# A decoder layer with a streamed mixture of experts: lead of the doubled slots, filled waits in the first stage, and the last pair's weights in halves

## The edit

The order with the doubled slots ahead is kept for one turn more (pairs 2 to 7), and the mixed order and the order of use follow two pairs later; the products of p are done after pair 10 instead of after pair 8. In the first stage the first chunk of w_in is loaded as three pieces with a semaphore each. TensorE starts with ten transposes of the identity and no longer waits for all constants first; five more transposes of the identity stand at each of two places ahead of routing results. The second half of w_out is asked for by GpSimd, not by ScalarE. The product that counts members comes after the gathers. In the last pair, up slots 6 and 7 and down slots 10 and 11 are loaded as two 512 KB pieces each, in the order in which TensorE reads them, and the last step multiplies piece by piece.

```diff
-    LEAD_TURNS = 2
-    PLE_TURN = 4
+    LEAD_TURNS = 3
+    PLE_TURN = 5
+    WARM = 10
...
-                sp.dma_start(w_in_sb[:, k, :], t["w_in"][0, k * P:(k + 1) * P, :]).then_inc(win_in[k], 16)
+                if k:
+                    sp.dma_start(w_in_sb[:, k, :], t["w_in"][0, k * P:(k + 1) * P, :]).then_inc(win_in[k], 16)
+                else:
+                    for n in range(NQKV):
+                        sp.dma_start(w_in_sb[:, 0, n * 512:(n + 1) * 512],
+                                     t["w_in"][0, 0:P, n * 512:(n + 1) * 512]).then_inc(first_win_in[n], 16)
...
-            with sp.Fori(LEAD_TURNS + 1, PAIRS // 2 - 1) as turn:
+            with sp.Fori(LEAD_TURNS + 1, PAIRS // 2 - 2) as turn:
...
+            pair_loads(PAIRS - 2, PAIRS - 2, False, BY_USE)
+            pair_loads(PAIRS - 1, PAIRS - 1, True, BY_USE[:6])
...
+            def last_pieces(slots):
+                for k in range(2):
+                    for s in slots:
+                        sp.dma_start(*last_piece(s, k)).then_inc(last_in[s][k], 16)
+
+            sp.wait_ge(slots_read, RING * before_last)
+            last_pieces((6, 7))
+            for s in (8, 9):
+                sp.dma_start(place(s, True), expert_slot(PAIRS - 1, s)).then_inc(landed(s, True), 16)
+            last_pieces((10, 11))
...
+            pool.wait_ge(bias_in, 16)
+            for g in range(2):
+                small(*w_out_half(g, 1), wout_in[2 * g + 1])
...
-                pool.wait_ge(gather_mm, 2)
+                pool.wait_ge(row_ready, 1)
...
-            pe.wait_ge(consts, 6)
-            pe.wait_ge(pool_chain, 3)
+            pe.wait_ge(pool_chain, 2)
+            for n in range(WARM):
+                pe.transpose(bank[:, 0, (n % 4) * P:(n % 4 + 1) * P], ident[:, :], ident[:, :])
...
             x_transposes(1)
+            pe.wait_ge(consts, 6)
+            pe.wait_ge(pool_chain, 3)
...
+            def keep_busy(n):
+
+                for at in range(n):
+                    pe.transpose(bank[:, 2, at % 4 * P:(at % 4 + 1) * P], ident[:, :], ident[:, :])
+
+            keep_busy(5)
             pe.wait_ge(member_ready, 2)
             pe.matmul(bank[:, 7, 0:E], before[:, :], member[:, 1, :], start=False, stop=True).then_inc(rank_mm, 1)
-            for j in range(NT):
-                mm = pe.matmul(bank[:, 4, 0:E], ones[:, :], member[:, j, :], start=(j == 0), stop=(j == NT - 1))
-            mm.then_inc(rank_mm, 1)
+            keep_busy(5)
             pe.wait_ge(sel_ready, 1)
             pe.wait_ge(h_ready, 4)
             gather_first(1, 0)
+            gather_first(1, 1)
...
+            def last_down(turn, i):
...
+                w = [slot_of(10 + e, True) for e in range(2)]
+                for k in range(2):
+                    for e in range(2):
+                        pe.wait_ge(last_in[10 + e][k], 16)
+                    for n in range(2):
+                        for e in range(2):
+                            mm = pe.matmul(bank[e * SLOTS:(e + 1) * SLOTS, 6 + n, :],
+                                           actT[:, 2 + k, e * SLOTS:(e + 1) * SLOTS],
+                                           w[e][:, k, n * 512:(n + 1) * 512], start=False, stop=(k == 1))
...
-            actv.wait_ge(bias_in, 16)
-            for g in range(2):
-                actv.dma_start(*w_out_half(g, 1)).then_inc(wout_in[2 * g + 1], 16)
```

More of the change, by code:

```diff
@@ L200, in build_program @@
         win_in = [sem(f"win_in{k}") for k in range(KD)]
+        first_win_in = [sem(f"first_win_in{n}") for n in range(NQKV)]
         wout_in = [sem(f"wout_in{k}") for k in range(4)]
@@ L224, in build_program @@
         dve_step = sem("dve_step")
+        last_in = {s: [sem(f"last_in{s}{k}") for k in range(2)] for s in (6, 7, 10, 11)}
         slots_read, pair_asked, y0_mm = sem("slots_read"), sem("pair_asked"), sem("y0_mm")
@@ L264, in slot_of, with last_piece @@
             return place(s, odd).rearrange("p (k n) -> p k n", k=4 if s < 8 else 2)
+        def last_piece(s, k):
+            m = slice(k * 1024, (k + 1) * 1024)
+            return place(s, True)[:, m], expert_slot(PAIRS - 1, s)[:, m]
         def landed(s, odd):
@@ L362, in _ @@
                 with sp.Fori(0, more) as r:
-                    with sp.Fori(0, PAIRS // 2) as turn:
+                    pair_loads(r * PAIRS + (PAIRS - 1), PAIRS - 1, True, BY_USE[6:])
+                    with sp.Fori(0, PAIRS // 2 - 1) as turn:
                         pair_loads(r * PAIRS + turn * 2 + PAIRS, turn * 2, False)
                         pair_loads(r * PAIRS + turn * 2 + (PAIRS + 1), turn * 2 + 1, True)
+                    pair_loads(r * PAIRS + (2 * PAIRS - 2), PAIRS - 2, False)
+                    pair_loads(r * PAIRS + (2 * PAIRS - 1), PAIRS - 1, True, BY_USE[:6])
             before_last = sp.value_load(n_i[0:1, 2:3], min_val=PAIRS - 2, max_val=PAIRS * ROUNDS_MAX - 2)
+            def last_pieces(slots):
[7 more added lines that the diff above has]
+            last_pieces((10, 11))
             sp.wait_ge(slots_read, RING * before_last + RING)
@@ L555, in qkv @@
                         pe.wait_ge(xt_ready, k // 4 + 1)
-                        pe.wait_ge(win_in[k], 16)
+                        if k:
+                            pe.wait_ge(win_in[k], 16)
                     for n in range(NQKV):
+                        if j == 0 and k == 0:
+                            pe.wait_ge(first_win_in[n], 16)
                         mm = pe.matmul(bank[:, 3 * j + n, :], xT[j][:, k, :], w_in_sb[:, k, n * 512:(n + 1) * 512],
@@ L786, in _ @@
             mm.then_inc(row_mm, 1)
-            gather_first(1, 1)
+            for j in range(NT):
+                mm = pe.matmul(bank[:, 4, 0:E], ones[:, :], member[:, j, :], start=(j == 0), stop=(j == NT - 1))
+            mm.then_inc(rank_mm, 1)
             def slot_transposes(i, b):
@@ L832, in down, with last_up @@
                             mm.then_inc(y0_mm, 1)
+            def last_up():
+                w = [slot_of(6 + e, True) for e in range(2)]
+                for k in range(4):
+                    for e in range(2):
+                        if k % 2 == 0:
+                            pe.wait_ge(last_in[6 + e][k // 2], 16)
+                    for e in range(2):
+                        mm = pe.matmul(bank[e * SLOTS:(e + 1) * SLOTS, 3, :], xTe[:, 4 + k, e * SLOTS:(e + 1) * SLOTS],
+                                       w[e][:, k, :], start=False, stop=(k == 3))
+                        if k == 3:
+                            mm.then_inc(slots_read, 1)
+            def last_down(turn, i):
+                pe.wait_ge(actt_ready, i + 1)
+                w = [weights(True, turn, i, 2, 0, e) for e in range(2)]
+                for n in range(2):
+                    for m in range(2):
+                        for e in range(2):
+                            mm = pe.matmul(bank[e * SLOTS:(e + 1) * SLOTS, 6 + n, :], actT[:, m, e * SLOTS:(e + 1) * SLOTS],
+                                           w[e][:, m, n * 512:(n + 1) * 512], start=(m == 0), stop=False)
+                            if n == 1 and m == 1:
+                                mm.then_inc(slots_read, 1)
+                w = [slot_of(10 + e, True) for e in range(2)]
+                for k in range(2):
+                    for e in range(2):
+                        pe.wait_ge(last_in[10 + e][k], 16)
+                    for n in range(2):
+                        for e in range(2):
+                            mm = pe.matmul(bank[e * SLOTS:(e + 1) * SLOTS, 6 + n, :],
+                                           actT[:, 2 + k, e * SLOTS:(e + 1) * SLOTS],
+                                           w[e][:, k, n * 512:(n + 1) * 512], start=False, stop=(k == 1))
+                            if k == 1 and n == 1:
+                                mm.then_inc(slots_read, 1)
+                        if k == 1 and n == 0:
+                            mm.then_inc(y0_mm, 1)
             def act_transposes(i):
@@ L863, in pair_step @@
                 gate_or_up(odd, turn, i, 1, 0)
-                gate_or_up(odd, turn, i, 1, 1)
+                if has_next:
+                    gate_or_up(odd, turn, i, 1, 1)
                 if previous is not None:
                     mix(previous, 1, 1)
+                if not has_next:
+                    last_up()
+                if previous is not None:
                     pe.wait_ge(mix_added, 4 * previous + 7)
@@ L877, in pair_step @@
                     pe.wait_ge(y1_ready, previous + 1)
-                down(odd, turn, i)
-                if not has_next:
+                if has_next:
+                    down(odd, turn, i)
+                else:
+                    last_down(turn, i)
                     for n in range(2):
```

## The program it belongs to

```python
def layer(x, p):                          # x 256 x 1024, p 256 x 256, float32, one layer
    q, k, v = split(rms_norm(x) @ w_in)   # w_in 1024 x 1536
    mix = concat(window_attention(...), block_attention(...))   # both with a bias by distance
    x = x + norms(mix) @ w_out            # w_out 1024 x 1024
    h = rms_norm(x)
    # router: best of 4 groups, then the best 2 of its 8 experts; 32 experts in all
    for token, expert, weight in chosen:
        x[token] += weight * ((silu(h[token] @ w_g[expert]) * (h[token] @ w_u[expert])) @ w_d[expert])
    # w_g, w_u 1024 x 512 and w_d 512 x 1024 for each expert: 6 MB of float32
    gate = sigmoid(rms_norm(x) @ w_ple_gate)                     # 1024 x 1024
    return x + gate * rms_norm(p @ w_ple_proj)                   # 256 x 1024
```

## Where the time went without the edit

| | before |
|---|---|
| median of three executions | 608.7 us |
| profiled execution, its own time | 608.52 us |
| span of the profiled execution | 606.8 us |
| PE busy | 578.4 us, 95% |
| DVE / ACT / POOL busy | 24% / 21% / 15% |
| bytes moved by DMA | 225.68 MB, mean 372 GB/s |
| DMA rate in most slices from 152 to 561 us | 416 to 425 GB/s |
| the same in slice 18 (258 to 273 us) | 302 GB/s |
| SyncE wait for slots 0 and 1 of pair 0 (L350) | 5.0 us |
| TensorE wait for the constants (L540) | 3.0 us |

### Profiler output for the unedited kernel

One profiled execution on the slowest core, in us unless ns is written; L12 is line 12 of the kernel. 1 busy time (PEld: TensorE's weight loads), 2 busy tenths in 40 slices (PEclk: granted clock), 3 DMA queues, 4 the chain that ended last, 5 costly groups with the idle time before them and its releaser, 6 DMA issues.

```text
span 606.8 us, 7103 instructions
## 1 busy us (share of the span) xinstructions
PE 578.4 (95%) x2410; PEld 239.6 (39%) x2410; DVE 144.5 (24%) x359; ACT 127.8 (21%) x333; POOL 91.9 (15%) x91
## 2 busy tenths in 40 slices
PE   7999999899999999899999998999999998888997
PEld 3454455733333333334343343333343433332445
DVE  1054863611211111111122110211111121111242
ACT  2029465412012020202021123012020202020031
POOL 2224321221011010101010110011010101000420
PEclk9999999989999999989999999999999999999999
DMA  8999967879999999979999999999999999999801
GB/s 346 302 241 371 419 238 300 312 279 422 420 418 422 421 422 419 423 302 424 421 421 420 419 422 420 416 420 421 419 423 419 422 421 421 419 422 421 339 17 52
DMA packets 37807, 225.68 MB, mean 372 GB/s; under 512 B 5673, under 2 KB 8305, under 8 KB 13212
## 3 DMA queue, kind: packets, MB, share of 16 engines
q1 hardware_dynamic: 32416, 218.90, 88.6%
q10 hardware_dynamic: 2812, 4.34, 2.4%
q0 software_dynamic: 2560, 2.19, 1.3%
HBM read 229.21 MB, written 2.19 MB: 381 GB/s over the span
## 4 chain that ended last, share of the span: by engine, by line
PE 72%; DMA 23%; DVE 2%; ACT 1%; issue 1%; POOL 1%; SPq 0%; DVEq 0%; POOLq 0%; ACTq 0%
PE bank L811 27%; PE bank L825 14%; DMA pg_space<-in_w_exp_down 9%; DMA ring<-in_w_exp_gate 8%; PE bank L845 7%; PE bank L558 6%; PE bank L918 5%; DMA ring<-in_w_exp_down 4%; PE bank L650 4%; PE bank L794 2%; PE bank L750 1%; PE bank L838 1%; PE bank L617 1%; DMA ring<-in_w_in 1%; PE bank L603 1%
## 5 line engine op out<-in xcount | busy, mean ns | idle before, releaser
L811 PE MATMUL bank<-ring,wo_space 128*64 128x512 f32 x640 | 147.4, 607 | 11.1 <-DMA ring<-in_w_exp_gate 7.7
L811 PEld LDWEIGHTS bank<-ring,wo_space 128*64 128x64 f32 x640 | 48.3, 140 | 105.9 <-issue 105.3
L1505 DVE TENSOR_TENSOR xs<-xs,bank 128x512 f32<-128x512 f32 x64 | 43.9, 688 | 141.8 <-PE bank L845 141.8
L845 PE MATMUL bank<-wo_space 128*128 128x512 f32 x128 | 67.2, 630 | 0.0
L495 POOL TENSOR_TENSOR wo_space<-zero 128x1024 f32<-128x1024 f32 x14 | 26.4, 1887 | 244.7 <-PE bank L794 244.7
L825 PE MATMUL bank<-pg_space,wo_space 128*64 128x512 f32 x256 | 57.1, 595 | 1.4 <-issue 0.8
L811 PE MATMUL bank<-wo_space 128*64 128x512 f32 x128 | 58.4, 599 | 0.0
L825 PE MATMUL bank<-ring,wo_space 128*64 128x512 f32 x256 | 56.9, 595 | 0.3 <-DMA ring<-in_w_exp_down 0.3
L558 PE MATMUL bank<-ring,xo_space 128*128 128x512 f32 x96 | 44.4, 614 | 0.4 <-DMA ring<-in_w_in 0.4
L1113 ACT ACTIVATE wo_space<-bank 128x512 f32<-128x512 f32 x16 | 9.6, 597 | 165.4 <-PE bank L811 165.4
L1115 ACT COPY wo_space<-bank 128x512 f32<-128x512 f32 x16 | 9.4, 587 | 146.7 <-PE bank L838 146.7
(11 more groups left out here) (202 smaller groups left out, 513.9 us busy)
## 6 DMA issues: line engine op xcount, KB each, us to landing
ring<-in_w_exp_gate SPq DMA_DIRECT2D x48, 1024.0 KB, 16.6
ring<-in_w_exp_up SPq DMA_DIRECT2D x32, 1024.0 KB, 18.4
ring<-in_w_exp_down SPq DMA_DIRECT2D x32, 1024.0 KB, 22.4
pg_space<-in_w_exp_down SPq DMA_DIRECT2D x32, 1024.0 KB, 26.5
spare<-in_w_exp_gate SPq DMA_DIRECT2D x8, 1024.0 KB, 21.6
qn_space<-in_w_exp_up SPq DMA_DIRECT2D x8, 1024.0 KB, 24.4
wo_space<-in_w_exp_up SPq DMA_DIRECT2D x8, 1024.0 KB, 20.4
wo_space<-in_w_exp_gate SPq DMA_DIRECT2D x8, 1024.0 KB, 19.9
```

Of the source, the lines that this page charges most:

```text
L811: mm = pe.matmul(bank[e * SLOTS:(e + 1) * SLOTS, 2 + part, :], xTe[:, 4 * half + k, e * SLOTS:(e + 1) * SLOTS], w[e][:, k, :], start=(half ...
L845: pe.matmul(bank[:, 4 * j + n, :], swT[:, j * P:(j + 1) * P], y_sb[:, n * 512:(n + 1) * 512], start=True, stop=True).then_inc(mix_mm, 1)
L1505: V.tensor_tensor(xn, xn, bank[:, 4 * j + n, :], ALU.add).then_inc(mix_added, 1)
```

## A guess before measuring

The weight stream, not TensorE, was taken as the bound from pair 1 on; 2.5 + 3 + 1.8 + 0.5 = 7.8 us, from 608.7 to 600.9 us. Less a little for overlap: 601.5 us, range 597.5 to 605.5 us.

## Timing with the edit

The kernel needs nearly the same time, 0.38% less.

The changed kernel took 605.37 us (median of 15 executions, 602.99 to 608.45) against 607.78 us (15 executions, 605.98 to 608.90) for the kernel before. The ratio is 0.9962, 95% interval 0.9949 to 0.9976: faster by 0.4%, about 2.3 us, where 7.2 us were forecast. The time lies 0.1 us inside the forecast range (597.5 to 605.5 us), and that is luck: the forecast started from the 608.7 us of three executions, where fifteen have a median of 607.78. The measured ratio, taken of 608.7 us, gives 606.4 us, outside the range.

A forecast was written before the change was run, and what follows sets the result against it.

The forecast's parts named there:

- bound by its stream of weights: From pair 1 on: the stream, not TensorE, sets the time, at full rate except where SyncE may ask for nothing.
- earlier gates in the first stage: First stage: the end moves by as much as its last gate; 2.5 us from first products, 3 us from routing.
- should still catch it before the end: After the longer lead: TensorE, with the p products moved along, catches the weight stream before the end; stream stays the bound.
- the way to the other side: Longer lead: TensorE no longer catches the stream by pair 15 and sets the end, 611 us; slower given 0.03.
- The term for the halves: Behind the last landing: 16 records take 3.65 us; with halves only 8 are left, saving 1.8 us.
- a shorter dry stretch: Change of slot order, at 260 us: the stretch where SyncE has nothing to ask for moves two pairs on, gaining 0.5 us.
- For the opening: First three products: 1.7 us from TensorE running before them and thirds, about 0.8 us earlier start; 2.5 us.
- For routing: Routing and pair 0: filled waits give 1.7 us in gate and up products, some 1.3 us in gathers; 3 us.

The follow-up runs named there:

- Alone the opening: Kernel before with ten transposes at the start, first chunk in thirds, no wait for constants, second half of w_out asked for by GpSimd: 606.94 us, ratio 0.9981.
- only the filled waits: Kernel before with only two times five transposes of the identity ahead of the two routing results; timed twice: 607.10 us, ratio 1.0000, and 607.64 us, ratio 0.9986.
- the second run with the filled waits alone: Repeat timing of the kernel before with only two times five transposes ahead of the routing results: 607.64 us against 608.38 us, ratio 0.9986.
- the routing changes alone: Kernel before with two times five transposes, gathers ahead of the counting product, GpSimd clearing rows once known: 606.92 us against 608.38 us, ratio 0.9973.

## Looking back

### Why the prediction missed the size of the gain

**The direction was right, and where the gain comes from.** The forecast took the kernel as bound by its stream of weights, with most of the gain coming from earlier gates in the first stage. With the first stage's changes alone, the kernel took 605.72 us against 608.15 us (ratio 0.9959, interval 0.9935 to 0.9982), as much as the whole change (0.9962, 0.9949 to 0.9976). That is the main cause of the measured outcome: the changes to the first stage let the loads of the first pairs be asked for earlier, so that in the profiles pair 4 starts at 224.2 instead of 228.2 us, and the longer lead and the halves together add nothing. Of the miss against the forecast sum of 7.8 us, the timed runs put 3.0 us on the first stage (2.5 us instead of 5.5) and 2.5 us on the rest (a loss of 0.2 us instead of a gain of 2.3). The profiles, of one execution each, put 1.55 and 3.2 us there.

**The step that failed outright was that TensorE, "with the p products moved along, should still catch it before the end" (it being the stream of weights).** It does not quite. With the order of doubled slots kept for three turns, TensorE last waits for weights at 315.8 us. Behind that it has a fixed amount of work, 250.3 us, and its last down products of expert weights begin at 562.6 us, 0.8 us after all weights are there (near 561.8 us, an estimate from the first scaling of w_ple_gate, whose load follows them). An earlier or more finely cut landing is worth nothing then. Three leads show it. With two turns and all else as changed, the ratio to the kernel before is 0.9928 (0.9907 to 0.9949); with three, 0.9962; with four, 1.0080 (1.0050 to 1.0111), where the last weights still land near 561.3 us and the last residual products start only at 574.8 us. The mechanism is that TensorE needs 26.5 us for a pair and the stream about 30 us. In the order with the doubled slots first, slots 0 and 1 come last, so TensorE starts each pair only when the whole pair has landed; in the order of use it wins back those 3.5 us for each pair that follows, less 8.7 us for the products of p. Two pairs fewer behind the change of order leave it about 7 us less to win back. Measured from the start of pair 4 to the last residual products, the longer lead costs 1.2 us with the halves in place (341.78 against 340.58 us); without them the profiles differ by 0.25 us and the ratios the other way (0.9947 with the longer lead, 0.9959 with the short), which is no measurable cost. The prediction had named this mechanism as the way to the other side, at 611 us; it came true, but only by about a microsecond, which took the tail's gain and not all of the rest.

**The term for the halves, 1.8 us, was counted as if TensorE did nothing but wait for the last landing.** In the last pair TensorE's own work nearly fills the time: with the short lead, from its first slot to the last residual products the pair takes 28.5 us with whole slots and 27.9 us with halves, so they are worth 0.6 us by these two profiles. The timed ratios, 0.9928 with halves and 0.9959 with whole slots, would give them 1.9 us, as forecast, with intervals that overlap. With the longer lead they cost 0.7 us (250.28 against 249.55 us from the last wait for weights), since the residual product that used to cover VectorE's multiplication now stands ahead of the up products, and a wait of 0.9 us lies open. From pair 4 on, 2.3 us were forecast (1.8 for the halves, 0.5 for a shorter dry stretch) and 0.9 us were lost in the profiles: the 3.2 us named above. So the halves gain 0.6 us or more with the short lead, and the longer lead takes that away.

**The terms of the first stage were each too large for the timed runs.** For the opening 2.5 us were forecast, because the first three products (of x with w_in) took 4.31 us and the same products later 2.58 us, and transposes ahead of them were to close that gap. Alone the opening gave 0.9981 (0.9964 to 0.9999), about 1.2 us. The ten transposes do not shorten those products reliably. Behind the same opening they took 2.84, 3.73, 3.78, 4.51, 4.54, 4.69 and 4.93 us in seven profiles, always from 6.4 to 6.5 us on. The traces' lists of clock changes say why: they begin with the rise to full clock, which came at 5.88, 8.34, 8.36, 9.90, 9.88, 10.19 and 10.75 us in the same seven, and at 9.71 us in the kernel before. But for 0.03 us, the later the rise, the longer the products take, and the ten transposes did not fix its moment. With the same first stage, pair 4 starts in that order too: 223.43, 224.20, 224.26, 225.03 and 225.39 us for a rise at 5.88, 8.34, 8.36, 9.90 and 10.19 us.

For routing 3 us were forecast from a clock of 0.50; transposes and new order together gave 0.9973 (0.9955 to 0.9990), about 1.6 us. In the two profiles of before and after this term came true almost whole: 1.1 us between the router's product and pair 0, and 1.8 us in pair 0, while the opening gave 0.8. The mechanism is real where it acts: pair 0's gate and up products take 13.93 us with the clock at 1.00, and 15.7 to 16.0 us in the profiles without the transposes. But the transposes alone gave 1.0000 and 0.9986, and one of the two profiles has the clock at 0.75 just ahead of pair 0 in spite of them. That the kernel before keeps its clock in a part of its executions too, so that there is less to win than its profile shows, is likely and was not shown. Both parts multiply to 0.9954, which is what the first stage gives as a whole. In the profiles the stream is 3.95 us ahead at pair 4, against 5.5 us forecast: 1.55 us more of the miss.

**The dry stretch at the change of order** was forecast to shrink by 0.5 us. It only moved: about 4.9 us of stream at 315 us instead of 4.3 us at 260 us. The next slot may be asked for only after the read of the slot that it replaces, and that read takes 5.2 to 5.4 us at a lowered clock, about what the two slots still ahead in the queue last (5 us at 421 GB/s). The lowered clock is not what makes the stretch dry, though: in a profile of the kernel before with only the filled waits, that read took 3.65 us, and the stream from 250 to 280 us ran at 360 GB/s, against 362 in the kernel before. How the stretch could be shortened stays open.

**What stays open.** What would bring the first rise of the clock forward reliably is not known. The timed gain of the short lead over the changed kernel, 2.1 us by the ratios, is larger than the 1.2 us behind pair 4 in the profiles, and the two intervals meet; its size is known only roughly, its sign from the four-turn run as well. The halves alone on the kernel before, and the new order in routing without the transposes and without the opening, were not run.

### What to carry to other kernels

Where one engine is fed by a faster or slower stream, ask at each change of order how far the engine is behind and how many steps it has left to win that back: a setting that is harmless in the middle (here 3.5 us won back a pair) can make the engine's own work the end. Here the halves were worth something only with the shorter lead, so two changes that each look harmless have to be timed together and apart. A wait ahead of the last landing is worth at most what the engine would still have to do without it; add up the engine's work in the last step before counting a finer landing as gained. And when the gain in question is of the size of the spread between executions, a single profile proves the mechanism, not the gain: take both.

### What the runs showed of the hardware

- The granted clock falls behind waits and costs time on top of the wait. The changed kernel's windows show TensorE idle for 3.0 of the 5 us from 310 us on, and then a clock of 0.66 from 315 to 320 us, in which 16 records take 5.23 us instead of 3.65. The Trainium skill, TensorE: Matmul & The Clock Gate, section on HAM oscillation, describes waits for DMA between groups of products that bring the clock down to its lower level each time; by that rule 0.66 is the mean of a stretch at 1.2 and at 2.4 GHz, and the trace agrees: its list of clock changes holds only 0.5 and 1.0. The table in the page's section "Why this matters for your kernels" advises against longer idle gaps between bursts of products. The idle time filled here was short (1.1 us in all in the five from 115 us in the kernel before, ahead of a clock of 0.50), and filling it was not always enough: the second run with the filled waits alone shows the clock at 0.91 from 110 us and 0.75 from 115 us.
- The clock shown as 1.00 ahead of its first recorded change is not the granted one. In the changed kernel's chain of waits eight transposes take 1.97 us at 4.45 us and eight of the same kind 0.87 us at 10.21 us, and the stretches around both show 1.00; but the trace's first clock change is a rise to full clock at 8.36 us, between the two.
- The spread between executions goes with the clock. Of the changed kernel's 15 executions, those at a mean granted clock of 0.986 took 607.3 and 608.5 us, those at 0.993 from 603.0 to 605.5 us, and the one at 0.996 took 603.3 us.
- A late first landing is kept through the first stage: in the profile of the routing changes alone the first chunk of w_in came 1.7 us late, the router's product was still 1.9 us late at 114.08 us, and pair 4 started at 227.04 us, only 1.2 us ahead of the kernel before, although pair 0 was 1.8 us shorter.
